# Two stages of a two-block kernel: the first norm in column chunks beside the products, and row sums spread straight from the statistics tile

**Profile.** The page is one execution under the profiler, slowest core; times in us unless marked ns, Lnnn a source line. Parts: engine busy times, 40 slices in busy tenths (PEclk is TensorE's granted clock), DMA queues, the critical chain, the costliest instruction groups (busy, mean ns, idle before and its releaser), DMA issues.

```text
span 2223.4 us, 31516 instructions
## 1 busy us (share of the span) xinstructions
PE 2151.6 (97%) x12156; PEld 1862.9 (84%) x12156; DVE 1282.0 (58%) x1661; ACT 807.6 (36%) x1313; POOL 1041.3 (47%) x720
## 2 busy tenths in 40 slices
PE   7999988999999999999998989999999999999898
PEld 6999976899999999888896668878888888888787
DVE  1899987820018976750005655676666666666753
ACT  3454534110228862220115764342222222222453
POOL 2788942043136756023276541055555555555700
PEclk9999999999999999999999999999999999999999
DMA  4111112311010013221202013211111111111421
GB/s 137 54 43 39 59 57 87 114 61 57 20 39 1 1 58 124 105 67 57 110 5 82 1 53 110 71 44 57 38 57 47 57 57 57 38 57 47 171 76 48
DMA packets 110603, 136.62 MB, mean 61 GB/s; under 512 B 6976, under 2 KB 92608, under 8 KB 110366
## 3 DMA queue, kind: packets, MB, share of 16 engines
q1 hardware_dynamic: 110494, 135.08, 18.4%
HBM read 118.26 MB, written 16.81 MB: 61 GB/s over the span
## 4 chain that ended last, share of the span: by engine, by line
PE 83%; DVE 5%; POOL 3%; ACT 3%; issue 3%; DMA 1%; SPq 0%; POOLq 0%; ACTq 0%; DVEq 0%
PE PS L354 47%; PE PS L2400 17%; PE PS L1740 3%; PE PS L394 2%; POOL side_sum L534 2%; PE PS L2123 1%; PE PS L1751 1%; PE PS L1049 1%; PE PS L1082 1%; PE PS L1780 1%; PE PS L383 1%; PE PS L1460 1%; PE PS L1793 1%; POOL wl L330 1%; PE PS L1738 1%
## 5 line engine op out<-in xcount | busy, mean ns | idle before, releaser
L2589 DVE TENSOR_TENSOR ff_acc<-ff_acc,PS 128x512 f32<-128x512 f32 x336 | 226.1, 685 | 188.8 <-PE PS L354 188.2
L354 PE MATMUL PS<-xh,wh 128*128 128x352 f32 (+2 forms) x944 | 287.6, 336 | 5.1 <-DVE xl L449 4.0
L354 PE MATMUL PS<-xl,wh 128*128 128x352 f32 (+2 forms) x944 | 286.1, 335 | 0.0
L354 PE MATMUL PS<-xh,wl 128*128 128x352 f32 (+2 forms) x944 | 285.5, 334 | 0.0
L354 PE MATMUL PS<-wh,xh 128*128 128x256 f32 (+1 forms) x776 | 227.8, 319 | 3.2 <-DVE rows L825 2.2
L2325 POOL TENSOR_TENSOR xl<-raw,xh 128x512 fp32r<-128x512 f32 x120 | 163.9, 1373 | 139.5 <-ACT xh L2454 139.5
L577 DVE SCALAR_TENSOR_TENSOR PS<-glu,conv_vec,PS 128x1040 f32<-128x1040 f32 x184 | 225.8, 1297 | 0.8
L354 PE MATMUL PS<-wl,xh 128*128 128x256 f32 (+1 forms) x776 | 226.2, 317 | 0.0
L354 PE MATMUL PS<-wh,xl 128*128 128x256 f32 (+1 forms) x776 | 225.7, 316 | 0.0
L354 PEld LDWEIGHTS PS<-xh,wh 128*128 128x128 f32 x944 | 175.0, 188 | 13.2 <-issue 5.8
L354 PEld LDWEIGHTS PS<-xl,wh 128*128 128x128 f32 x944 | 174.6, 188 | 8.0
(11 more groups left out here) (404 smaller groups left out, 4955.4 us busy)
## 6 DMA issues: line engine op xcount, KB each, us to landing
h_rows<-rows SPq DMA_DIRECT2D x24, 512.0 KB, 2.6
rows<-h_rows SPq DMA_DIRECT2D x24, 512.0 KB, 3.4
dn_raw<-in_w_ffn_down_dram SPq DMA_DIRECT2D x22, 512.0 KB, 3.5
raw<-in_gla_w_in_dram SPq DMA_DIRECT2D x10, 1024.0 KB
raw<-in_w_ffn_gate_dram SPq DMA_DIRECT2D x20, 512.0 KB
raw<-in_w_ffn_up_dram SPq DMA_DIRECT2D x20, 512.0 KB
raw<-in_conv_w_in_dram SPq DMA_DIRECT2D x16, 512.0 KB
raw<-in_w_in_dram SPq DMA_DIRECT2D x8, 1024.0 KB
```

The source lines that it names most:

```text
L354: last = nc.tensor.matmul(out_of(c, cn), s, x[:, c0:c0 + cn], start=n == 0 and m == 0, stop=n == len(terms) - 1 and m == 2)
L2589: nc.vector.tensor_tensor(x, x, PS[:, dn_bank(p, n), :], ALU.add).then_inc(dn_left, 1)
```

**Starting point.**

| | before |
|---|---|
| median of 3 runs | 2227.83 us (2223.51 to 2237.15) |
| profiled execution, its own time | 2225.16 us |
| span of the profile | 2223.4 us |
| PE busy in the span | 2151.6 us (97%) |
| DVE / ACT / POOL busy | 1282.0 / 807.6 / 1041.3 us |
| PE busy, 300 to 350 us; granted clock | 39.08 of 50 us; 0.90 |
| PE busy, 350 to 400 us; granted clock | 47.83 of 50 us; 0.97 |
| PE busy, 1180 to 1200 us; granted clock | 16.56 of 20 us; 0.91 |

**Computes.**

```python
# block one, convolution mixer
u = h @ w_in + b_in                       # 1024 -> 3072
a, ga, z = jnp.split(u, 3, axis=-1)
glu = a * jax.nn.sigmoid(ga)
c = conv_general_dilated(glu, w_dw, 31 taps, causal, per channel) + b_dw
c = jax.nn.silu(layer_norm(c, norm_g, norm_b))     # over the 1024 channels
y = (c * jax.nn.silu(z)) @ w_out + b_out
h = layer_norm(DN_ALPHA * h + y, post_ln_g, post_ln_b)
...
# block two, forgetting attention, 8 heads of 64, 1024 tokens
scores = q @ k.T * scale + c_i - c_j, causal mask
probs = jax.nn.softmax(scores, axis=-1)
a = probs @ v
mix = concat([rms_norm(a), rms_norm(m)]); h = h + rms_norm(mix @ w_out)
```

**Change tried.** The norm's four column chunks have new borders, and mean, variance, centring and scaling are now made by these four chunks. The last channel tile's second half of taps is made in two column parts, and the norm of the first chunk is put between the taps of the second part; its mean and variance products go into the last tile of the input projection. The output product's first two row tiles are begun with the first half of the channels, between the statistics of the other chunks. The matrix of the output product is split by ScalarE and GpSimd alone, the last unit is loaded in another place, the three gain rows are loaded in one go, and the load of the second GLA weight unit (`U_GQK + 1`) is issued at row tile 5. PSUM banks of the row tiles and the order of their transposes are new. In the attention the copy of the row sums to 512 columns on VectorE is gone: eight products read them with a broadcast, ScalarE's copy of the spread goes ahead of the next exponentials, and GpSimd scales the weight rows three steps later against the masks. Parts that only move code are left out of this diff.

```diff
-CHUNKS4 = [(0, 176), (176, 176), (352, 352), (704, 336)]
+CHUNKS4 = [(0, 144), (144, 128), (272, 384), (656, 384)]
...
         def conv_in_tensor(pe):
             for tile in range(1, 2 * U_CO):
                 pe.wait_ge(unit_ready, tile // 2 + 1)
+                if tile == 2 * U_CO - 1:
+                    mean_rest(pe, 0, 3)
+                    mean_last(pe, 0, 3)
                 for c in range(3):
                     conv_chunk_products(pe, tile, c)
+                    if (tile, c) == (2 * U_CO - 1, 0):
+                        variance(pe, 0)
...
+                if q == 6 * U_CO - 7:
+                    unit_high(act, U_CO, CO_SLOTS[0])
+                if q == 6 * U_CO - 5:
+                    act.wait_ge(unit_ready, U_CO + 1)
+                    unit_high(act, U_CO + 1, CO_SLOTS[1])
+                if q == 6 * U_CO - 4:
+                    squares(act, 0)
+                if q == 6 * U_CO - 3:
+                    deviation(act, 0)
+                if q == 6 * U_CO - 2:
+                    gate_silu(act, 0)
...
+            for k in range(KT):
                 for j in range(half):
                     if k > 0:
                         tap(k - 1, half + j)
-                    if k < KT:
-                        tap(k, j)
+                    tap(k, j)
                 if k > 0:
-                    dve.wait_ge(tap_done, done[k - 1])
-                    dve.wait_ge(tap_added, k * SIDE_TAPS)
-                    nc.vector.tensor_tensor(glu[:, k - 1, PAD:], acc[(k - 1) % 2], side_sum[(k - 1) % 2][:], ALU.add).then_inc(conv_ready, 1)
+                    finish(k - 1)
+            first = CHUNKS4[0][1]
+            for j in range(half):
+                tap(KT - 1, half + j, 0, first + PAD)
+            finish(KT - 1, 0, first)
+            for j in range(half):
+                tap(KT - 1, half + j, first + PAD, T - first - PAD)
+                if j == 0:
+                    centre(dve, 0)
+                if j == 4:
+                    normalise(dve, 0)
+                if j == 7:
+                    gate(dve, 0)
+            finish(KT - 1, first, T - first)
+            gated_low(dve, 0)
...
+        def mean_rest(pe, c, bank, n=1):
+
+            c0, cn = CHUNKS4[c][0], sum(CHUNKS4[c + i][1] for i in range(n))
             pe.wait_ge(summed, KT - 2)
-            for c, (c0, cn) in enumerate(CHUNKS3):
-                nc.tensor.matmul(PS[:, c, 0:cn], ones_mean[:], tile_sum[:, c0:c0 + cn], start=True, stop=False)
-            pe.wait_ge(conv_ready, KT)
-            for c, (c0, cn) in enumerate(CHUNKS3):
-                nc.tensor.matmul(PS[:, c, 0:cn], ones_mean[:], conv_chunk(c)[:, KT - 1, :], start=False, stop=True).then_inc(mean_ready, 1)
-            for c, (c0, cn) in enumerate(CHUNKS3):
-                pe.wait_ge(squared, c + 1)
-                for k in range(KT):
-                    last = nc.tensor.matmul(PS[:, 3 + c, 0:cn], ones_mean[:], conv_sq[:, k, c0:c0 + cn], start=k == 0, stop=k == KT - 1)
-                last.then_inc(var_ready, 1)
+            nc.tensor.matmul(PS[:, bank, 0:cn], ones_mean[:], tile_sum[:, c0:c0 + cn], start=True, stop=False)
+
+        def mean_last(pe, c, bank, n=1):
+            c0, cn = CHUNKS4[c][0], sum(CHUNKS4[c + i][1] for i in range(n))
+            pe.wait_ge(conv_ready, KT + (c > 0))
+            nc.tensor.matmul(PS[:, bank, 0:cn], ones_mean[:], glu[:, KT - 1, PAD + c0:PAD + c0 + cn], start=False, stop=True).then_inc(mean_ready, n)
+
+        def variance(pe, c):
+            pe.wait_ge(squared, c + 1)
+            if c == 3:
+                pe.wait_ge(conv_normed, 2)
+            for k, x in enumerate(squares_of(c)):
+                last = nc.tensor.matmul(stat_bank(VAR_AT, c), ones_mean[:], x, start=k == 0, stop=k == KT - 1)
+            last.then_inc(var_ready, 1)
+
+        def centre(dve, c):
+            dve.wait_ge(mean_ready, c + 1)
+            nc.vector.tensor_tensor(fine(c), fine(c), over_channels(stat_bank(MEAN_AT, c), CHUNKS4[c][1]), ALU.subtract)\
+                .then_inc(centered, 1)
+
+        def normalise(dve, c):
+            dve.wait_ge(std_ready, c + 1)
+            rstd = stat_bank(VAR_AT, c)
+            dve_own.step(dve, nc.vector.reciprocal(rstd, rstd))
+            nc.vector.tensor_tensor(fine(c), fine(c), over_channels(rstd, CHUNKS4[c][1]), ALU.mult).then_inc(conv_normed, 1)
...
+        def gated_high(eng, copy, c):
+            c0, cn = CHUNKS4[c]
+            eng.wait_ge(conv_gated, c + 1)
+            if c == 0:
+                eng.wait_ge(conv_tile, 6 * U_CO)
+            if c == 3:
+                eng.wait_ge(unit_ready, U_D + 1)
+                eng.wait_ge(gated_hi, 3)
+            copy(xh[:, :, c0:c0 + cn], fine(c)).then_inc(gated_hi, 1)
...
         def conv_norm_vector(dve):
...
-            matrix_high(1)
-            matrix_high(2)
-            normalise(0)
-            normalise(1)
-            dve.wait_ge(unit_ready, U_CO + 3)
-            matrix_high(3)
-            gate(0)
-            gate(1)
-            low(0)
-            normalise(2)
-            low(1)
-            normalise(3)
-            gate(2)
-            low(2)
-            gate(3)
-            low(3)
+            centre(dve, 1)
+            centre(dve, 2)
+            centre(dve, 3)
+            normalise(dve, 1)
+            normalise(dve, 2)
+            gate(dve, 1)
+            gated_low(dve, 1)
+            normalise(dve, 3)
+            gate(dve, 2)
+            gate(dve, 3)
+            gated_low(dve, 2)
...
         def conv_norm_scalar(act):
...
+            gated_high(act, nc.scalar.copy, 0)
+            unit_high(act, U_CO + 2, CO_SLOTS[2])
+            squares(act, 1)
+            act.wait_ge(mean_ready, 4)
+            unit_high(act, U_D, CO_SLOTS[3])
+            squares(act, 2)
+            squares(act, 3)
+            deviation(act, 1)
+            deviation(act, 2)
+            gate_silu(act, 1)
+            deviation(act, 3)
+            gated_high(act, nc.scalar.copy, 1)
+            gate_silu(act, 2)
+            gate_silu(act, 3)
+            gated_high(act, nc.scalar.copy, 3)
...
+                    for s, vec in enumerate((I["conv_b_out"][0], I["post_ln_g"][0], I["post_ln_b"][0])):
+                        sp.dma_start(gain3[s][:], bcast_row(vec, D)).then_inc(gain_in, 16)
             for t, (c0, n) in enumerate(TILES):
                 s = t % 3
+                if t == 5:
+                    load_unit(sp, U_GQK + 1)
...
+            def early(t, x, w, first=False):
+
+                cols = slice(TILES[t][0], TILES[t][0] + P) if t else slice(0, P)
+                for k in range(4):
+                    for half in range(2):
+                        nc.tensor.matmul(PS[:, bank_of(t) + half, :], x[:, k, cols], of_slots(CO_SLOTS, k)[w][:, half * HALF:(half + 1) * HALF],
+                                         start=first and k == 0, stop=False)
+
+            def rest(t):
+                cols = slice(TILES[t][0], TILES[t][0] + P) if t else slice(0, P)
+                for k in range(4, KT):
+                    for m, (x, w) in enumerate(((xh, 0), (xh, 1), (xl, 0))):
+                        for half in range(2):
+                            ins = nc.tensor.matmul(PS[:, bank_of(t) + half, :], x[:, k, cols], of_slots(CO_SLOTS, k)[w][:, half * HALF:(half + 1) * HALF],
+                                                   start=False, stop=k == KT - 1 and m == 2)
+                ins.then_inc(dense_done, 1)
+
+
+            pe.wait_ge(conv_normed, 1)
+            mean_rest(pe, 1, 4, 2)
+            mean_rest(pe, 3, 3)
+            pe.wait_ge(unit_ready, U_CO + 2)
+            pe.wait_ge(conv_left, 6 * U_CO)
             pe.wait_ge(gated_hi, 1)
-            pe.wait_ge(std_ready, 1)
-            dense_stage(lambda k: xh[:, k, 0:P], lambda k: of_slots(CO_SLOTS, k)[0], 0, first=True)
-            pe.wait_ge(unit_ready, U_GQK)
-            dense_stage(lambda k: xh[:, k, 0:P], lambda k: of_slots(CO_SLOTS, k)[1], 0)
+            early(0, xh, 0, first=True)
+            early(0, xh, 1)
+            mean_last(pe, 1, 4, 2)
+            mean_last(pe, 3, 3)
+            early(1, xh, 0, first=True)
+            early(1, xh, 1)
+            variance(pe, 1)
             pe.wait_ge(gated_lo, 1)
-            dense_stage(lambda k: xl[:, k, 0:P], lambda k: of_slots(CO_SLOTS, k)[0], 0, last=True).then_inc(dense_done, 1)
+            early(0, xl, 0)
+            early(1, xl, 0)
+            variance(pe, 2)
+            variance(pe, 3)
+            pe.wait_ge(unit_ready, U_CO + 4)
+            rest(0)
+            rest(1)
...
+                if t == 3:
+                    pe.wait_ge(gated_hi, 3)
+                else:
+                    pe.wait_ge(gated_lo, sum(c < c0 + P for c, _ in CHUNKS4))
                 if t == 2:
-                    pe.wait_ge(std_ready, 3)
-                after(pe, dense_left, t - 2)
+                    pe.wait_ge(conv_normed, 3)
+                if t == 3:
+                    pe.wait_ge(conv_normed, 4)
```

(146 more changed lines are left out.)

78 lines of the change are left out of this document (22 added, 56 removed).

**Outcome.** The kernel now needs 1.4% less time.

The changed kernel took 2198.01 us (median of 4 runs, 2194.20 to 2199.83) against 2225.67 us before on the same chip: the ratio is 0.9864, with a 95% interval of 0.9832 to 0.9896, so it is 1.0 to 1.7% faster. The profiled execution took 2194.20 us with a span of 2192.5 us; that of before had 2223.4 us. The spans differ by 30.9 us.

A forecast was written before the change was run, and what follows sets the result against it. TensorE, 97% busy, was taken to bound the kernel; -10 us in the convolution and -9 us in the attention gave 2227.8 - 19 = 2209 us, with a range of 2198 to 2224 us.

The forecast's parts named there:

- What bounds it: Whole kernel: TensorE, 97% busy, bounds it; the change is worth what it takes out of TensorE's idle time in two stages.
- The convolution's term: In the convolution's norm, 12.5 us of TensorE waits, less 3.5 us, with some slow-clock products gone: -10 us.
- The attention's term: In the attention, 13.7 us of TensorE waits go, part moving to the scores through short turns: -9 us.
- The eight half-width products: In the attention, eight half-width products replace four and cost about as much, since two halves can overlap.
- The row chain: Convolution's output rows: held by gain-row loads that wait for the last gate; TensorE may wait 1 to 2 us for transposes.
- The other side: Around row tiles 2 to 4, VectorE's late norm and gain rows hold TensorE about 22 us: 2241 us; chance 0.06.

**Why the prediction was right about the places and too small in size.**

The kernel became 1.4% faster (2198.0 us against 2225.7; ratio 0.9864), because TensorE, which is busy for 97% of the time, lost waits in two stages. Its idle time fell by 9.8 us in the convolution stage and by 13.2 us in the attention, and its busy time by another 4.6 and 4.4 us, for the most part because its products no longer run slowly behind such waits. Together the convolution stage gave 14.4 us and the attention 17.6 us in the profiled executions. I had forecast 2209 us, within 1% of the time before as the likeliest case (0.58; 0.36 for more than 1% faster), with a range from 2198 to 2224 us. The measured median stands on the range's lower edge, and as a share of the time before it lies just beyond it (0.9864, where 2198 us of the 2227.8 us before are 0.9866).

- **What bounds it.** I took the change to be worth what it takes out of TensorE's idle time. That was right, but not the whole: of 26.2 us of waits that I had named (12.5 in the convolution, 13.7 in the attention), 4.5 us are left, and 9.0 us of busy time went with them.
- **The convolution's term, -10 us.** The mechanism was right and the size too small; the stage gave 14.4 us. I had taken 12.5 us of waits and given 3.5 back for the first gated columns and 1 to 2 for the first transposes, which leaves 2 to 3 us of the 10 for slow products. Idle time fell by 9.8 us, and busy time by 4.6 us: up to the fifth row tile of the output product the mean granted clock was 0.93 before and is 1.00. With the norm of the first 144 columns put back behind VectorE's convolution taps, all else kept, the GLA loop begins 12.9 us later, with 6.7 us more idle time, and the clock up to that row tile is 0.94 again. So the place of this norm among the taps is most of the stage's gain. The other edits of the stage were not taken apart.
- **The attention's term, -9 us.** This is the step that failed: it gave 17.6 us. I listed 13.7 us of waits and then took a third off, because "short turns move part of the wait to the scores", without a row that showed it. They don't: idle time fell by 13.2 us. With only ScalarE's copy of the spread row sums put back behind the exponentials, the waits for that copy are 7.6 us again and the stage gets 8.5 us longer. The other 4.4 us were busy time, for the most part the clock, which I had not priced here at all. With the weight rows scaled at their old steps, in front of the masks, a wait of 3.3 us comes back and costs 5.0 us. With VectorE's copy of the row sums and the late copy of the spread both put back, the stage is 11.0 us longer; these two copies and the masks' wait are the cause of the attention's gain.
- **Chance in the size.** 1.5 of the attention's 17.6 us are a stretch of low clock in the profiled execution of the kernel before (1310.75 to 1323.03 us, 0.86). The same products behind the same wait of 1.6 us ran at 1.00 when both copies were put back. Without it the attention gave 16.1 us, which is still 7 us more than forecast. The times of the whole kernels, 27.7 us apart in their medians, are not free of such stretches either: the profiled executions lie 30.9 us apart.
- **The eight half-width products.** I expected them to cost about as much as the four full-width ones that they replace, since two halves can overlap. The cost was right: two passes through the array for each product are seen in the records, and 16 passes 64 columns wide took 1.09 us where 8 passes 128 wide took 1.16 us. That the alternate halves are the reason was not tested.
- **The row chain.** I expected that the rows of the output still wait for their gain rows, and that TensorE may wait 1 to 2 us for the first transposes. Both came, the second with 2.2 us.
- **The other side.** My strongest way to a slower kernel was that VectorE, late with its norm, and the gain rows would hold TensorE for about 22 us. They never did. VectorE's taps, with the sum that ends them, end at 316.8 instead of 307.7 us, but the fourth row tile has its columns in time: TensorE has no wait of 0.5 us or more between 318 and 371 us.

The attention's part alone, put on the kernel before, brings the same 17.6 us, so nothing of it hangs on the other stage.

On the clock: after the wait of 3.44 us in the kernel before, the window from 1195 to 1200 us has a granted clock of 0.66, with eight score products in 2.94 us; where the wait is gone, the clock stays at 1.00 and they take 1.77 us. The Trainium skill, "TensorE: Matmul & The Clock Gate", section "What's actually happening", states that a gate sets TensorE's clock by how busy the engine has been recently, to 1.2 or 2.4 GHz. These rows agree with it; the slow stretch told of in the last section, with TensorE busy all the time, does not, and there the measurement counts.

On the half-width products the Trainium skill, "TensorEngine Tiling (Array Packing)", section "When to Use Tiling", names column tiling for a stationary side of 64 or fewer columns, as a factor of two at 64. The 1.09 us for 16 passes against 1.16 us for 8 agree with that.

**What to carry to other kernels.**

Where TensorE bounds the kernel, a wait of some 3 us is worth its length and the slow products behind it (3.3 us of wait cost 5.0 us here): price it from the window behind it (granted clock, and the same group of products at both levels), not from the wait alone. Waits of about 1 us that recur each turn came back whole when one copy was put behind two exponentials; don't discount them without a row that shows what would take their place. And before two small losses are called overlapping, split each into idle and busy time: here the idle times added up, and only the clock differed between the executions. Work that waits for a transfer belongs behind the next few pieces of work that others wait for.

**What the runs showed of the hardware that was not expected.**

The clock can fall without any wait that the profile shows. In the execution of the kernel with VectorE's copy of the row sums put back, the start of the GLA loop ran slowly while TensorE was busy all the time; its windows:

```profile
651.40:670.00 18.60, 18.60 (x93) 18.34 (x93) 11.04 (x27) 11.40 (x16) 8.42 (x10) 0.55 0.00 1
670.00:680.00 10.00, 10.00 (x55) 9.48 (x55) 5.74 (x9) 3.55 (x9) 4.89 (x7) 0.81 0.00 0
680.00:690.00 10.00, 10.00 (x84) 9.64 (x82) 8.60 (x19) 9.81 (x20) 5.01 (x6) 1.00 0.01 2
```

Its scores begin 490.5 us after the GLA loop, in the changed kernel 482.2 us, with the same code between them: 8.3 us from one such stretch. From 600 to 700 us TensorE has no wait longer than 0.5 us. What set it off was not found.

Nor does the same short wait always bring the clock down. A wait of 1.6 us was followed by a granted clock of 0.86 and 0.84 in two executions, up to the next turn's spread, and of 1.00 in a third. This is why single whole times of these kernels can't be compared to a few microseconds, and why a stage is better compared by its idle and its busy time apart: the idle time repeated to 0.8 us, the busy time did not.
